# bf16 copies of the late weights, made in DRAM at the start of the delta-rule phase of a hybrid encoder block

**Profiler page.** The page is one execution under the profiler, slowest core; times in us unless marked ns, Lnnn a source line. Parts: engine busy times, 40 slices in busy tenths (PEclk is TensorE's granted clock), DMA queues, the critical chain, the costliest instruction groups (busy, mean ns, idle before and its releaser), DMA issues.

```text
span 8845.8 us, 127345 instructions; the slowest of 8 cores (8811.9 to 8845.8 us)
## 1 busy us (share of the span) xinstructions
PE 5231.3 (59%) x25822; PEld 2552.6 (29%) x25822; DVE 4330.6 (49%) x13450; ACT 3473.2 (39%) x10740; POOL 1617.4 (18%) x2805
## 2 busy tenths in 40 slices
PE   2345556555565555655656555565377764878777
PEld 1122223222232222322223222333133322333333
DVE  3455556555655555664565565565022223454544
ACT  3344444444444444444444444444122213353433
POOL 0011112112111112211111111221100002232322
PEclk9665555556556555555655555555698887899988
DMA  4321121112102111111210211000511114343433
GB/s 136 125 93 44 39 63 49 48 29 72 39 30 77 48 39 58 53 44 28 78 39 30 77 44 44 6 1 1 108 43 48 48 53 50 61 46 64 47 58 58
DMA packets 316341, 468.06 MB, mean 53 GB/s; under 512 B 226896, under 2 KB 253264, under 8 KB 281808
## 3 DMA queue, kind: packets, MB, share of 16 engines
q1 hardware_dynamic: 88032, 387.98, 12.4%
q0 software_dynamic: 227568, 71.94, 7.8%
HBM read 481.47 MB, written 50.33 MB: 60 GB/s over the span
## 4 chain that ended last, share of the span: by engine, by line
PE 41%; DVE 19%; ACT 16%; issue 14%; DMA 5%; POOL 2%; DVEq 1%; ACTq 1%; SPq 0%; POOLq 0%
PE pbig L161 27%; PE psm L161 11%; ACT arena L186 10%; DVE arena L214 8%; DVE arena L189 7%; ACT arena L219 6%; PE pbf L165 3%; POOL arena L189 2%; DMA arena<-hT_d 2%; DVE arena L220 2%; DVE arena L203 2%; DMA arena<-ffn_down 1%; DVEq L74 1%; DMA arena<-w_in 1%; ACTq L74 1%
## 5 line engine op out<-in xcount | busy, mean ns | idle before, releaser
L161 PE MATMUL pbig<-arena 128*128 128x512 bf16 (+3 forms) x12750 | 3591.2, 413 | 1745.3 <-ACT arena L186 490.1
L189 POOL TENSOR_TENSOR arena<-arena 128x128 bf16<-128x128 bf16 (+1 forms) x2424 | 1390.0, 602 | 6345.3 <-DVE arena L189 1952.5
L161 PE MATMUL psm<-arena 128*128 128x128 bf16 (+4 forms) x10256 | 1875.6, 282 | 961.5 <-DVE arena L189 443.2
L161 PEld LDWEIGHTS pbig<-arena 128*128 128x128 bf16 (+1 forms) x12750 | 1409.3, 117 | 3538.7 <-issue 2799.3
L214 DVE SCALAR_TENSOR_TENSOR arena<-arena 128x512 f32<-128x512 f32 (+1 forms) x1632 | 1330.3, 824 | 793.4 <-ACT arena L219 394.3
L186 ACT ACTIVATE arena<-arena 128x512 f32<-128x512 f32 (+4 forms) x1992 | 1007.6, 511 | 1180.5 <-DVE arena L214 557.0
L161 PEld LDWEIGHTS psm<-arena 128*128 128x128 bf16 (+1 forms) x10256 | 994.6, 124 | 1628.8 <-issue 1422.6
L165 PE MATMUL pbf<-arena 128*128 128x128 bf16 x2816 | 648.0, 286 | 898.9 <-ACT arena L219 320.8
L189 DVE TENSOR_TENSOR arena<-arena,pbig 128x128 bf16<-128x128 bf16 (+2 forms) x1450 | 498.0, 355 | 1170.1 <-PE pbig L161 574.7
L219 ACT CAST arena<-psm 128x128 bf16<-128x128 f32 x2796 | 673.8, 271 | 771.2 <-PE psm L161 729.2
L189 DVE TENSOR_TENSOR arena<-arena,psm 128x128 bf16<-128x128 bf16 (+1 forms) x2390 | 628.6, 283 | 699.0 <-ACT arena L219 390.9
(11 more groups left out here) (37 smaller groups left out, 2011.4 us busy)
## 6 DMA issues: line engine op xcount, KB each, us to landing
arena<-hT_d SPq DMA_DIRECT2D x264, 1024.0 KB, 4.8
arena<-ffn_up POOLq DMA_DIRECT2D x176, 256.0 KB, 5.1
arena<-x SPq DMA_DIRECT2D x64, 512.0 KB, 4.2
x_d<-arena SPq DMA_DIRECT2D x32, 512.0 KB, 3.3
arena<-x_d SPq DMA_DIRECT2D x32, 512.0 KB, 4.2
out<-arena SPq DMA_DIRECT2D x32, 512.0 KB, 2.9
arena<-w_in POOLq DMA_DIRECT2D x48, 256.0 KB, 6.1
hT_d<-arena SPq DMA_DIRECT2D x8, 1024.0 KB, 11.6
```

The source lines that it names most:

```text
L161: return self.op("pe", lambda t: t.matmul(out.ap, lhsT=lhsT.ap, rhs=rhs.ap, start=start, stop=stop), reads=lhsT.b + rhs.b + ([] if start e ...
L189: return self.op(eng, lambda v: v.tensor_tensor(out=out.ap, in0=a.ap, in1=b.ap, op=op), reads=a.b + b.b, writes=out.b)
```

**Timings so far.**

| what | value |
|---|---|
| median of 3 runs (lowest to highest) | 8877.6 us (8876.5 to 8879.83) |
| time of the profiled execution | 8847.42 us |
| span of its slowest core (core 2) | 8845.8 us |
| busy: TensorE, VectorE, ScalarE, GpSimd | 5231.3, 4330.6, 3473.2, 1617.4 us |
| hardware-queue DMA (SyncE) | 387.98 MB, 12.4% of 16 engines' span |
| software-queue DMA (GpSimd) | 71.94 MB, 7.8% of 16 engines' span |
| mean DMA rate | 53 GB/s |

**Task.**

```
h = rmsnorm(x, norm1_w)
p, q, k, v, z, bf, bb, af, ab, g_pool, g_dn = split(h @ w_in)
pm = multiscale_pool(p)                      # windows 2, 4, 8, 16
y_pool = (einsum('bsgc,gcd->bsgd', pm, pool_w) * pool_scale) @ pool_out
q, k, v = silu(dwconv_centered([q, k, v], qkv_conv_w)); q, k L2-normalised
o = gated_delta_rule(q, k, v, g_f, beta_f) + flip(gated_delta_rule(flipped, g_b, beta_b))
y_dn = (rms(o) * dn_norm_w * silu(z)) @ dn_out
merged = sigmoid(g_pool) * y_pool + sigmoid(g_dn) * y_dn
x = x + merged @ w_o
u = dwconv_centered(rmsnorm(x, norm2_w) @ ffn_up, ffn_conv_w, ffn_conv_b)
gate, val = split(u)
x = x + (silu(gate) * val) @ ffn_down
return rmsnorm(x, final_norm_w)
```

**Patch.** At the start of phase 2, ahead of everything else that GpSimd does there, eight weight matrices are copied with a cast from their float32 inputs to bf16 tensors in DRAM, in sixteen transfers. Phase 3 then loads its weights from these copies, without a cast, from SyncE: the resident ones in one transfer each instead of one per 128 rows, and ffn_up tile by tile as before. The masks (bands) and pool_w still come by GpSimd.

```diff
--- before.py
+++ after.py
@@ -565,6 +565,25 @@
         P.barrier()
         A.reset(p2_mark)
         A2 = Arena(arena_t[:, 0:NKT * S], NKT * S)
+        cvw = {}
+
+        def convert(name, src_ap, rows, cols, nsplit):
+            dst = nc.dram_tensor("cv_" + name, [rows, cols], BF16).ap()
+            buf = Buf("cv_" + name)
+            ds_ = dsem("cv_" + name)
+            step = rows // nsplit
+            for i in range(nsplit):
+                P.dma("pool", ds_, dst[i * step:(i + 1) * step, :], src_ap[i * step:(i + 1) * step, :], writes=[buf])
+            cvw[name] = (dst, buf)
+
+        convert("gp", w_in[:, OFF_GP:OFF_GP + D], D, D, 2)
+        convert("gd", w_in[:, OFF_GD:OFF_GD + D], D, D, 2)
+        convert("dn", dn_out, D, D, 2)
+        convert("po", pool_out, 512, D, 1)
+        convert("wo", w_o, D, D, 2)
+        convert("wp", w_in[:, OFF_P:OFF_P + 512], D, 512, 1)
+        convert("fd", ffn_down, FFN, D, 2)
+        convert("fu", ffn_up, D, 2 * FFN, 4)
 
         big, sm, bfb, bfs = psum_sets("p2", sm_on_big=True)
         PRE0 = 2
@@ -963,13 +982,17 @@
     bands = A.alloc([128, 20, 128], BF16, "bands")
     P.ld("pool", dsem("bands"), bands, cst_d[:, NB:NB + 20 * 128].rearrange("p (a b) -> p a b", a=20))
     wp = A.alloc([128, NKT, 512], BF16, "wp")
-    P.ld("pool", dsem("wp"), wp, w_in[:, OFF_P:OFF_P + 512].rearrange("(k p) c -> p k c", p=128))
+    cvw = L["cvw"]
+
+    def ld_cv(dst, name, rearr, **kw):
+        src, buf = cvw[name]
+        P.dma("sp", dsem("ld_" + name), dst.ap, src.rearrange(rearr, **kw), reads=[buf], writes=dst.b)
+
+    ld_cv(wp, "wp", "(k p) c -> p k c", p=128)
     poolw = A.alloc([128, 4, 128], BF16, "poolw")
     P.ld("pool", dsem("poolw"), poolw, L["pool_w"].rearrange("g c d -> c g d"))
     wo_sb = A.alloc([128, NKT, D], BF16, "wo_sb")
-    d_wo = dsem("wo")
-    for k in range(NKT):
-        P.ld("pool", d_wo, wo_sb[:, k, :], L["w_o"][k * 128:(k + 1) * 128, :])
+    ld_cv(wo_sb, "wo", "(k p) c -> p k c", p=128)
     onTb = A.alloc([128, NH, 512], BF16, "onTb")
     d_onb = dsem("onb")
     p_tok = A.alloc([128, 8, 512], BF16, "p_tok")
@@ -980,13 +1003,10 @@
     W_gd = A.alloc([128, NKT, D], BF16, "W_gd")
     W_dn = A.alloc([128, NKT, D], BF16, "W_dn")
     W_po = A.alloc([128, 4, D], BF16, "W_po")
-    d_W = [dsem("W%d" % i) for i in range(4)]
-    for k in range(NKT):
-        P.ld("pool", d_W[0], W_gp[:, k, :], w_in[k * 128:(k + 1) * 128, OFF_GP:OFF_GP + D])
-        P.ld("pool", d_W[1], W_gd[:, k, :], w_in[k * 128:(k + 1) * 128, OFF_GD:OFF_GD + D])
-        P.ld("pool", d_W[2], W_dn[:, k, :], L["dn_out"][k * 128:(k + 1) * 128, :])
-        if k < 4:
-            P.ld("pool", d_W[3], W_po[:, k, :], L["pool_out"][k * 128:(k + 1) * 128, :])
+    ld_cv(W_gp, "gp", "(k p) c -> p k c", p=128)
+    ld_cv(W_gd, "gd", "(k p) c -> p k c", p=128)
+    ld_cv(W_dn, "dn", "(k p) c -> p k c", p=128)
+    ld_cv(W_po, "po", "(k p) c -> p k c", p=128)
     tmpa = Ring([A.alloc([128, 512], F32, "tmpa%d" % i) for i in range(1)])
     tmpb = Ring([A.alloc([128, 512], F32, "tmpb%d" % i) for i in range(1)])
     mT = A.alloc([128, NKT, 512], BF16, "mT")
@@ -1083,9 +1103,7 @@
     actT = A.alloc([128, NFT, 1024], BF16, "actT")
     act_b = [Buf("act%d" % j) for j in range(NFT)]
     wdn_sb = A.alloc([128, NFT, D], BF16, "wdn_sb")
-    d_wd = dsem("wdn")
-    for j in range(NFT):
-        P.ld("pool", d_wd, wdn_sb[:, j, :], L["ffn_down"][j * 128:(j + 1) * 128, :])
+    ld_cv(wdn_sb, "fd", "(j p) c -> p j c", p=128)
     ust = [[A.alloc([128, 1026], F32, "ust%d_%d" % (i, r)) for r in range(2)] for i in range(2)]
     wups = [(A.alloc([128, NKT, 128], BF16, "wup%d" % i), dsem("wup%d" % i)) for i in range(4)]
     chunk_list = [(B_, j_, gv_) for B_ in range(4) for j_ in range(NFT) for gv_ in range(2)]
@@ -1097,7 +1115,9 @@
             _, j_, gv_ = chunk_list[c]
             colw_ = gv_ * FFN + j_ * 128
             wt_, ds__ = wups[c % 4]
-            P.ld("pool", ds__, wt_, L["ffn_up"][:, colw_:colw_ + 128].rearrange("(k p) c -> p k c", p=128))
+            fu_src, fu_buf = cvw["fu"]
+            P.dma("sp", ds__, wt_.ap, fu_src[:, colw_:colw_ + 128].rearrange("(k p) c -> p k c", p=128),
+                  reads=[fu_buf], writes=wt_.b)
             loaded[0] += 1
 
     cvt = [[A.alloc([128, 512], F32, "cvt%d_%d" % (i, hf)) for hf in range(2)] for i in range(2)]
```

**Predicted.** The prediction took the conversion queued ahead of head 0's weights, fully exposed, to decide the time: 8877.6 + 235 - 117 = 8995.6, say 8995 us. Range 8920 to 9160 us; chance of slower 0.89.

**After the run.** New time over old: 1.014, so slower.

The changed kernel took 9001.15 us (median of 10 runs, 8996.13 to 9110.79) against 8879.7 us for the kernel before (10 runs, 8856.07 to 8935.88), a ratio of 1.014 with a 95% interval of 1.0108 to 1.0172. It is slower by 121 us.

What follows compares the result with a forecast made beforehand.

Steps and rivals of the forecast that it cites:

- The whole conversion: Start of phase 2: sixteen casting copies of 13.9 M elements lie wholly on the path before head 0's first matmul, estimated 235 us.
- two bounds: Conversion time: 177 us at the old casting loads' rate at share 1, 302 us if 276 GB/s limits reading and writing together.
- The waits between pieces of a copy: GpSimd's queue, start of phase 2: pieces of one copy share a buffer mark, so each waits for the one before; no separate size.
- The strongest way to the other side: Start of phase 2: most conversion runs beneath the projections, 60 us exposed, time about 8820 us; chance of faster 0.08.
- The gains in phase 3: Phase 3 weight loads from bf16 copies: merge weights 47 us, ffn_down 65, ffn_up 5, in all 117 us back.
- The weights of the merge stage: Merge stage: a chain of casting loads becomes 10.5 MB of bf16 at 211 GB/s, 50 us, saving 47 us.
- the ffn_down chain: 22 ffn_down loads, one after another, become 5.8 MB at 211 GB/s, 27 us plus some latency, saving 65 us.
- the last small term: 176 ffn_up loads move from GpSimd to SyncE; matmuls hardly waited for them, so a gain of 5 us.
- the gains at the starts of 3a and 3b: Faster weight loads: 47 us saved on the merge stage's weights and 65 us on ffn_down.

**Why the prediction was right.**

The main cause of the result: sixteen casting copies, 27.8 MB written and 55.6 MB read, stand in GpSimd's queue ahead of the four weight loads that the projections of head 0 wait for. The first matmul of the delta-rule phase came 250.3 us later (463.2 against 212.9 us, mean of the cores), with TensorE idle and the DMA engines 0.77 to 0.96 busy. Phases 3a and 3b then start sooner, which gave back 137 us, and phase 3b itself lost some of that again; 121 us of difference remain between the medians, 156 between the profiled spans. With the copies alone added to the kernel before, and nothing reading them, the first matmul came equally late, at 464.0 us, and the other stages up to phase 3b took within 4 us of what they took before.

- **The whole conversion is exposed, as forecast, and its size was nearly right: 235 us were estimated, 250.3 measured.** The mechanism was right. The size was a choice between two bounds, 177 us (the rate of the old casting loads into SBUF at full share) and 302 us (their HBM read rate taken as a limit for reading and writing together), so that it came within 15 us is in part luck. Neither bound was the rate: from 250 to 400 us the copies landed 111 to 114 GB/s of bf16, which with twice as many bytes read is 333 to 342 GB/s read and written. No run shows whether the memory or the DMA engines, 0.85 to 0.96 busy there, set this rate. The Trainium skill, HBM Reference, Specifications (TRN2), gives about 358 GB/s as a core's share with both cores of a pair at work; by that figure the 83.4 MB read and written would take an estimated 233 us, and the trace's 250.3 us are 7% above it.
- **The waits between pieces of a copy, which the prediction named beside the volume, play no part.** With a mark of its own for each piece GpSimd had issued everything by 212 us, and the first matmul still came at 464.6 us. The place in the queue decides, not the blocked issue: with the four weight loads put ahead of the copies it came at 212.9 us.
- **The strongest way to the other side (the copies share the DMA engines with the projections, 60 us exposed) is a real mechanism but a dear one.** It doesn't arise in the changed kernel, where head 0's weights stand last in GpSimd's queue: with all copies and weight loads issued without a wait, the weights still landed some 250 us later. With the weight loads put ahead of the copies, hT blocks landed in 26.1 us instead of 4.9 and the phase took 156 us longer than before; at 8939.63 us (1.004) the kernel was still slower. The Trainium skill, DMA: Bandwidth & Descriptors, Issuing engines are not separate DMA queues, says that transfers started by different engines run on the same sixteen DMA engines and interleave. The trace agrees: SyncE's blocks slowed fivefold beside GpSimd's copies.
- **The gains in phase 3 were right in place and too small in size.** The weights of the merge stage were to give 47 us and gave 55.8; the ffn_down chain was to give 65 and gave 81.0. The one load of all ffn_down bytes took 20.1 us, not 27: a rate of 5.77 MB in 20.1 us, 287 GB/s, where I had taken 211 from a stretch at a DMA share of 0.68.
- **The step that failed is the last small term: the ffn_up tiles were to give 5 us, and phase 3b became longer, by 46.2 us in the profiled executions.** The prediction counted the tiles as a small gain because the matmuls hardly waited for them. Part of the 46.2 us belongs to the one execution that was profiled: it was 32 us below its median before, and the kernel before with only the copies added took 1469.7 us in this stage, against 1452.3 before and 1498.5 after. Measured against these two, the change cost this stage 29 to 46 us; no run with bf16 tiles took less than 1494.9 us in it on the mean. It was not the shorter pause before the stage: with a pause of 100 us put back it took 1500.0 us. It was not the issuing engine either: with the bf16 tiles issued by GpSimd it took 1500.6 us. The cast of the old tiles and their slower landing (5.1 us, against 3.1 after) are what is left, and how they helped is only read from the traces (last section), not shown by a run.
- **The sum.** Forecast: +235 - 117 = +118 us. The profiled spans give +250.3 - 3.3 - 55.8 - 81.0 + 46.2 = +156.4, the medians +121. Term by term, the exposed conversion was forecast 15 us too small, the gains at the starts of 3a and 3b 25 us too small (112 against 136.8), and a loss of 29 to 46 us in 3b stood as a gain of 5. By the profiled spans the forecast was 38 us too low; that it met the difference of the medians within 3 us is luck.
- **That the idea itself pays was shown by moving the copies.** Issued one at a time between the tiles of the delta rule, where the DMA share had been 0.13 to 0.15, they cost 41 us of phase 2 (6038.4 against 5997.0), and the kernel took 8801.26 us, 0.9917 of the time before.

**What to carry to other kernels.**

Preparing data early is not free because it is early: look for a load that the next stage waits for behind it in the same queue, and price all that stands in front. For a cast from DRAM to DRAM neither a casting load's rate by bytes landed nor its read rate taken for reading and writing gave the price here; they bracketed it (177 and 302 us around 250). Then look at the DMA share of the stretch where the work is put: the same copies cost 250 us ahead of a stage that needed its weights, 156 us beside one that needed the bandwidth, and 41 us spread over one that needed neither. Taking waits out of the issue order changed nothing here, since the queue behind it was full either way. And the FFN, whose loads had only been made faster, came out slower: read every stage again after a change, also one from which nothing was expected.

**What the runs showed of the hardware that was not expected.**

A stage can become slower where its loads become faster. In phase 3b each pair of up-projection tiles (gate and value) is a step of two groups of 16 matmuls, with some small ones at their edges. After the change TensorE mostly waits once per step, for ScalarE; the next group takes 5.3 to 6.2 us and the one behind it 3.6 (TensorE in order of time, after, core 5: start us, us, operation, count, idle before and releaser):

```profile
7512.37 5.30 PE L161 MATMUL pbig<-arena 128*128 128x512 bf16 x16 [3.71 <-ACT arena L186]
...
7525.21 5.30 PE L161 MATMUL pbig<-arena 128*128 128x512 bf16 x16 [3.71 <-ACT arena L186]
...
7538.05 6.24 PE L161 MATMUL pbig<-arena 128*128 128x512 bf16 x16 [3.71 <-ACT arena L186]
...
7551.83 6.18 PE L161 MATMUL pbig<-arena 128*128 128x512 bf16 x16 [3.71 <-ACT arena L186]
```

Before, TensorE waited twice in many steps, 1.6 to 2.0 us each time, sometimes for a tile that landed late and otherwise for ScalarE, and the groups behind these waits took 3.6 to 3.9 us (the same view, before, core 3):

```profile
7522.62 3.87 PE L161 MATMUL pbig<-arena 128*128 128x512 bf16 x16 [1.79 <-ACT arena L186]
7528.37 3.61 PE L161 MATMUL pbig<-arena 128*128 128x512 bf16 x16 [1.70 <-DMA arena<-ffn_up]
7534.03 3.87 PE L161 MATMUL pbig<-arena 128*128 128x512 bf16 x16 [1.87 <-ACT arena L186]
7540.03 3.61 PE L161 MATMUL pbig<-arena 128*128 128x512 bf16 x16 [1.95 <-ACT arena L186]
7545.44 3.87 PE L161 MATMUL pbig<-arena 128*128 128x512 bf16 x16 [1.62 <-ACT arena L186]
7551.21 3.61 PE L161 MATMUL pbig<-arena 128*128 128x512 bf16 x16 [1.72 <-DMA arena<-ffn_up]
```

A step is 11.4 us here, and 12.84 to 13.8 above. On this core about 30 of some 80 steps took under 12.25 us, on core 5 after about 10. The granted clock of the stage was 0.90 on the mean before and 0.86 after, between its levels of 2.4 GHz (1.00) and 1.2 GHz (0.50). Over one group behind an idle stretch of 3.71 us (after, core 5) and one behind 1.79 us (before, core 3) it was (third column from the right):

```profile
7512.40:7517.60 5.20, 5.20 (x20) 2.02 (x21) 1.51 (x2) 2.40 (x5) 0.97 (x2) 0.67 0.01 3
```

```profile
7522.60:7526.40 3.80, 3.68 (x19) 1.58 (x20) 1.37 (x2) 2.48 (x5) 2.78 (x4) 1.00 0.39 36
```

So after 3.7 us of idling the lower level held for part of the group, after 1.8 us it did not. Over the whole stage this is a tendency: on core 5 after, about 70 of 80 groups behind idle stretches of 3.2 to 5 us took over 4.2 us; on core 3 before, about 12 of 55 behind stretches of 1.0 to 2.2 us did.

TensorE waited for ffn_up tiles far more often before (core 1 before, from 7400 us, then core 1 after, from 7550 us; us in total, times, longest us):

```profile
PE pbig L161 <- DMA arena<-ffn_up: 44.7, 27, 2.9
```

```profile
PE pbig L161 <- DMA arena<-cv_fu: 2.7, 2, 1.5
```

The cores of the kernel before point the same way, though not strictly: from 7400 us on, core 2 waited 10 times for a tile and took 1475 us in phase 3b, cores 1 and 7 waited 27 and 28 times and took 1438 and 1437, but core 4 waited 30 times and took 1459. That late tiles cause the faster steps is read from such order and counts. No run delayed the tiles on purpose, so it stays open.

The other surprise is the rate of casting copies from DRAM to DRAM: 110 to 114 GB/s of landed bf16 at a DMA share of 0.95 to 1.02 (two stretches each with and without waits between the pieces), against 138 GB/s at 0.88 for the same cast into SBUF. Queueing behind other copies doesn't explain it: issued one at a time between tiles of the delta rule, a piece of 2816 KB of ffn_up took 29.2 us to land (median of four), which is 99 GB/s, and pieces of 1024 KB took 8.0 to 11.4 us, which is 92 to 131 GB/s.
